# 217 more matmuls at the end of TensorE's program, with the moving operand at several offsets

### What does this kernel compute?

```python
def conv_ffn(x, w_in, conv_w, conv_b, w_out):
    S = x.shape[1]
    a, b = jnp.split(x @ w_in, 2, axis=-1)
    a_pad = jnp.pad(a, ((0, 0), (CONV_W - 1, 0), (0, 0)))
    a = sum(conv_w[k] * a_pad[:, k:k + S] for k in range(CONV_W)) + conv_b
    return (jax.nn.gelu(a) * b) @ w_out
...
        ffn = conv_ffn(x, ffn_w_in[layer], ffn_conv_w[layer], ffn_conv_b[layer], ffn_w_out[layer])
        x = layer_norm(ALPHA * x + ffn, ln2_g[layer], ln2_b[layer])
```

### Which lines change?

At the end of TensorE's program stand eight calls of a new function, 217 matmuls in all. Each call makes 3 matmuls that move 512 columns of `wh` into bank 3, and 24 that hold 128x128 of slot 1's weights and move 256 columns of `mixh` or `mixl` into bank 2. The moved columns begin 0, 32, 192, 224, 16 or 160 bytes past a multiple of 1024. The seventh call has an additional matmul of 64 columns, and the eighth another order of the three operand pairs. They wait for nothing and signal nothing, and nothing reads their results.

```diff
@@ -1802,6 +1802,27 @@
             ffn("f1", B_FFN1, "n4")
 
 
+            high = mixh[:, :, :, :].rearrange("p a k t -> p (a k t)")
+            low_ = mixl[:, :, :, :].rearrange("p a k t -> p (a k t)")
+
+            def another(shift, small=False, weights_first=False):
+                for n in range(3):
+                    pe.matmul(bank[3][:, :], high[:, n * P:(n + 1) * P],
+                              wh[n][:, 0:4, :].rearrange("p k c -> p (k c)"), start=True, stop=True)
+                if small:
+                    pe.matmul(bank[3][:, 0:64], wh[2][:, 0, :], high[:, 0:64], start=True, stop=True)
+                for k in range(KT):
+                    cols = slice(k * T + shift // 4, (k + 1) * T + shift // 4)
+                    steps = [(wh, high), (wl, high), (wh, low_)] if weights_first else [(wh, high), (wh, low_), (wl, high)]
+                    for w, moved in steps:
+                        pe.matmul(bank[2][:, 0:T], w[1][:, k, :], moved[:, cols], start=True, stop=True)
+
+            for shift in (0, 32, 192, 224, 16, 160):
+                another(shift)
+            another(0, small=True)
+            another(0, weights_first=True)
```

### What did one profiled run look like?

One profiled execution on the slowest core, in us unless ns is written; L12 is line 12 of the kernel. 1 busy time (PEld: TensorE's weight loads), 2 busy tenths in 40 slices (PEclk: granted clock), 3 DMA queues, 4 the chain that ended last, 5 costly groups with the idle time before them and its releaser, 6 DMA issues.

```text
span 1006.8 us, 20008 instructions
## 1 busy us (share of the span) xinstructions
PE 951.1 (94%) x7010; PEld 861.1 (86%) x7018; DVE 667.0 (66%) x1204; ACT 525.9 (52%) x966; POOL 130.4 (13%) x154
## 2 busy tenths in 40 slices
PE   7999999999999888989799999998899989999995
PEld 5899999999899876757699999996788678999995
DVE  5566666666666857874866666668576576666666
ACT  5545555555444547654645555555466455555553
POOL 3000000000100402630600000006100060000001
PEclk9999999999999999999999999999999999999998
DMA  7555555556465475213365555553654346555552
GB/s 249 183 190 177 177 177 190 178 172 225 155 210 170 145 243 167 96 37 126 105 227 188 187 188 188 186 184 111 231 173 154 123 135 202 188 188 188 188 189 78
DMA packets 48226, 172.89 MB, mean 172 GB/s; under 512 B 6031, under 2 KB 6479, under 8 KB 48060
## 3 DMA queue, kind: packets, MB, share of 16 engines
q1 hardware_dynamic: 44732, 159.78, 48.0%
q0 software_dynamic: 3456, 12.61, 4.1%
HBM read 171.29 MB, written 1.07 MB: 171 GB/s over the span
## 4 chain that ended last, share of the span: by engine, by line
PE 79%; DVE 9%; ACT 5%; DMA 4%; issue 1%; POOL 1%; SPq 0%; POOLq 0%; ACTq 0%; DVEq 0%
PE bank L1318 17%; PE bank L1319 17%; PE bank L1320 17%; PE ysum L1366 6%; PE ysum L1368 6%; PE ysum L1367 6%; DVE sb_wl L806 4%; DMA sb_raw<-in_stream 4%; ACT sb_wh L417 2%; PE bank L1397 2%; PE ysum L1410 1%; PE ysum L1404 1%; ACT sb_xh L442 1%; DVE sb_z L852 1%; ACT sb_pr L462 1%
## 5 line engine op out<-in xcount | busy, mean ns | idle before, releaser
L806 DVE TENSOR_TENSOR sb_wl<-sb_raw,sb_wh 128x1024 fp32r<-128x1024 f32 x300 | 388.9, 1299 | 174.9 <-ACT sb_wh L417 173.6
L1318 PE MATMUL bank<-sb_xh,sb_wh 128*128 128x256 f32 x1360 | 384.1, 282 | 4.5 <-DVE sb_t_a L1230 2.5
L1319 PE MATMUL bank<-sb_xl,sb_wh 128*128 128x256 f32 x1360 | 380.6, 280 | 0.0
L1320 PE MATMUL bank<-sb_xh,sb_wl 128*128 128x256 f32 x1360 | 380.6, 280 | 0.0
L417 ACT ACTIVATE sb_wh<-sb_raw 128x1024 fp32r<-128x1024 f32 x300 | 314.5, 1053 | 120.3 <-PE ysum L1368 48.2
L1318 PEld LDWEIGHTS bank<-sb_xh,sb_wh 128*128 128x128 f32 x1360 | 257.0, 189 | 13.9 <-issue 5.6
L1320 PEld LDWEIGHTS bank<-sb_xh,sb_wl 128*128 128x128 f32 x1360 | 258.8, 190 | 0.0
L1319 PEld LDWEIGHTS bank<-sb_xl,sb_wh 128*128 128x128 f32 x1360 | 256.1, 188 | 1.5
L1366 PE MATMUL ysum<-sb_wh,sb_mh 128*128 128x512 f32 x208 | 81.7, 393 | 3.2 <-DVE sb_ml L816 3.2
L1367 PE MATMUL ysum<-sb_wl,sb_mh 128*128 128x512 f32 x208 | 81.7, 393 | 0.0
L1368 PE MATMUL ysum<-sb_wh,sb_ml 128*128 128x512 f32 x208 | 81.7, 393 | 0.0
(11 more groups left out here) (264 smaller groups left out, 1440.0 us busy)
## 6 DMA issues: line engine op xcount, KB each, us to landing
sb_raw<-in_stream SPq DMA_DIRECT2D x300, 512.0 KB, 3.3
sb_bias<-rel_rows POOLq DMA_DIRECT2D x12, 384.0 KB, 3.7
sb_bias<-in_alibi POOLq DMA_DIRECT2D x8, 256.0 KB, 3.1
sb_gb<-in_ln_g POOLq DMA_DIRECT2D x4, 512.0 KB, 4.1
sb_gb<-in_ln_b POOLq DMA_DIRECT2D x4, 512.0 KB, 6.7
sb_x_tok<-in_x SPq DMA_DIRECT2D x2, 512.0 KB, 3.8
sb_memf<-in_mem_t POOLq DMA_DIRECT2D x1, 1024.0 KB, 6.2
out<-sb_x_tok SPq DMA_DIRECT2D x2, 512.0 KB, 2.6
```

The costliest lines, as they stand in the source:

```text
L806: dve.tensor_tensor(wl[slot][:, :, :], raw[slot][:, :, :], wh[slot][:, :, :].bitcast(F32), ALU.subtract).then_inc(split_l, 1)
L1318: pe.matmul(out, wh[slot][:, k, :], mov_h(k), start=k == 0, stop=False)
L1319: pe.matmul(out, wh[slot][:, k, :], mov_l(k), start=False, stop=False)
L1320: last = pe.matmul(out, wl[slot][:, k, :], mov_h(k), start=False, stop=k == KT - 1)
```

### What were the times without the change?

| | |
|---|---|
| median of 3 timed executions | 1008.67 us (1006.59 to 1010.71) |
| time of the profiled execution | 1008.49 us |
| span in its profile | 1006.8 us |
| PE busy | 951.1 us (94%), 7010 instructions |
| PEld (weight loads) busy | 861.1 us (86%), 7018 instructions |
| DVE busy | 667.0 us (66%) |
| ACT busy | 525.9 us (52%) |
| POOL busy | 130.4 us (13%) |
| granted TensorE clock, mean | 0.989 of full speed |
| chain that ended last | PE 79%, DVE 9%, ACT 5%, DMA 4% |

### What was predicted before the run?

TensorE was taken to bound the kernel up to its last matmul. Added matmuls of 28.1 us, with about 10.7 us free beside the tail, grow the span by 17.6 us: 1026 us, 1023.5 to 1032 in 8 of 10 cases.

### What happened to the run time?

| | before | after |
|---|---|---|
| median | 1008.72 us (1006.59 to 1010.71, 4 runs) | 1026.93 us (1025.81 to 1028.54, 4 runs) |
| profiled execution: time / span | 1008.49 / 1006.8 us | 1025.81 / 1024.2 us |
| PE busy | 951.1 us, 7010 instructions | 979.1 us, 7235 instructions |
| granted clock, mean | 0.989 | 0.993 |

A trace can lack a few records of matmuls, so the two counts need not differ by exactly 217.

The account below looks back on a forecast made before the run.

Parts of the forecast that it names:

- forecast span: End of the program: the last added matmul has left TensorE's array at about 1024.4, against a span of 1006.8 before.
- the sum: Added matmuls on TensorE: 22.6 us, 5.4 us and less than 0.1 us, 28.1 us in all; the span grows 17.6 us.
- the idle stretch: After the old last matmul, beside VectorE, GpSimd and the store: TensorE is free for about 10.7 us.
- The norm and the store are not delayed: Tail of the kernel: the norm waits for the old last rows' signals, which come as before; new matmuls run beside it.
- The price of the added work: Added matmuls, by distance of starts: 192 at 0.118 us, 24 at 0.227 us, one of 64 columns below 0.1 us.
- The offset of the moved columns: Five moved groups, 120 matmuls: operands beginning 16 to 224 bytes off take twice as long, 14 us more, 1040 us; 7%.
- weight loads hide behind matmuls: Added matmuls on TensorE: weight loads cost nothing extra, so the price is the distance of starts, 0.118 or 0.227 us each.

### Why was the prediction right, and where a reason in it was not?

**The main cause.** The added 217 matmuls need 28.3 us of TensorE. About 10.7 us of that lie beside the last norm and the store, during which TensorE had been idle; the rest, 17.6 us, moves the end of the program. The time rose by 18.2 us, from 1008.72 to 1026.93; the spans of the two profiled executions differ by 17.4 us. That the forecast span (1024.4 us) and the measured one (1024.2) agree to 0.2 us is partly luck: counted from the start of the old last matmul, the end of the span moved out by 18.0 us (10.94 to 28.94), 0.4 more than the sum has, and in the profiled execution the old work ended 0.60 us earlier. With only three of the eight calls (a call is 27 matmuls) left the kernel took 1009.54 us against 1010.7 before (ratio 0.9994, 0.9975 to 1.0013), so what fits in the idle stretch is free. With the eight calls made twice it took 1056.43 us, 45.7 more than the kernel before on the same chip, and there the second eight took their full 28.2 us.

**The norm and the store are not delayed.** The forecast said that they wait for the old signals alone. From the old last matmul to VectorE's last start are 6.63 us before (995.86 to 1002.49) and 6.63 us after (995.26 to 1001.89). The store starts 6.14 us behind that matmul before and 6.15 after, and from 1006.10 to 1013.20 the DMA moves nothing any more. This held.

**The price of the added work.** Forecast: 0.118 us per matmul of 256 moved columns and 0.227 per one of 512, read as distances of starts, 28.1 us in all. Measured: 28.3 us. This held to 1%. The 0.118 is the slower of two paces that the kernel before shows for this shape; 18 matmuls take 2.12 us in one place (0.118 each) and 2.04 us in another (0.113). The faster one would have given 27.2 us. Had one read the length of the rows instead (0.28 and 0.39 us), the sum would have been 63 us.

**The offset of the moved columns.** The forecast gave 7% to the case that matmuls whose moved columns begin 16 to 224 bytes off cost twice as much, 14 us. With all offsets 0 the 24 matmuls of a call took 0.07 to 0.13 us less in the trace, and the kernel took 1026.91 us, 16.2 more than the kernel before on the same chip. So in these calls the offset costs about half a microsecond in total. It is the difference of the two paces above, and the slower one occurs at offset 0 too.

**The reason given for the price was only half right.** The forecast said that weight loads hide behind matmuls. At 256 moved columns the matmul and the weight load are almost equally long, so the load is hidden only just. With half of the moved columns in each added matmul the distance fell from 0.118 to 0.112 us, and the kernel still took 1023.26 us instead of the 1012 us that halving would give. With 64 weight columns held instead of 128 on top of that, it fell to 0.060 us and 1013.0 us. With 64 moved columns and 128 held it was 0.111 us again while the clock was full. So the load of 128 fp32r columns takes 0.111 to 0.112 us and sets the pace for fewer moved columns, and at 512 (0.227 us) the moved columns do. The sum was safe from this because each row that it was read from had the same shape as the added work.

The Trainium skill, TensorE: Matmul & The Clock Gate, section "LDWEIGHTS (loading the stationary operand)", has the load's time in ns as the number of columns held divided by 1.2. An estimate by that rule is 107 ns for 128 and 53 ns for 64. For 128 the traces agree, at 111 to 112 ns, a few ns above. For 64 they only fit it: 60 ns was measured with 128 moved columns, which alone need 57 ns (a quarter of 227), so the load can be anything up to 60. The same page of the Trainium skill, section "Back-to-back issue gap", says that the spacing in a stream of loads and matmuls is set by both, and has about 81 ns for 128 moved columns; the measured distance in this fp32r stream is 112 ns, and the measurement decides here.

**Open.** What decides between the two paces was not isolated. At offset 0 the 24 matmuls of the first call take 2.83 us and those of most later ones 2.73 to 2.75; those of the seventh call, which stand behind one matmul of 64 moved columns, take 2.83 to 2.91. No single offset was tried alone. What sets the 0.060 us at 64 held and 128 moved columns, the load or the moved columns, is open too.

### What carries over to other kernels?

To price work that is added to an engine, take the distance of two starts of instructions with the same shape on both sides (columns moved and columns held), and first subtract the stretch in which that engine is idle and the chain runs elsewhere. If the shape changes, the price is the longer of weight load and moved columns: here moving fewer than 256 columns against 128 held ones saved almost nothing. The stream with 64 moved columns also lost half of its granted clock, 18.7 us, so look at that number before explaining a time.

### What did the runs show of the hardware that was not expected?

With 64 moved columns and 128 held in each of the 192 added matmuls, one start each 0.111 us and no gap between rows (PE 3.80 of 3.80 us busy, weight loads the same), the granted clock fell from 1.00 (2.4 GHz) to 0.50 (1.2 GHz) about 4 us after such matmuls began, and stayed there for the last 38 us. With 128 moved columns at the same distance of starts it stayed at 1.00 for the whole 24 us. All four runs with 64 columns have the low mean clock (0.969 to 0.972); what in this stream brings the fall was not isolated. A busy share of 1 in the rows did not keep the clock up; the kernel took 1042 us, where 1023 us was measured with twice as many moved columns. The pace doubled with the fall (0.111 to 0.213 us) although weight loads set it, and the row of one load in the trace grew from 0.19 to 0.33 us, so the loads run at the granted clock too.
